# Two bounces through HBM stored in rows of 4096 bytes, and the first feed-forward weights loaded after them

**Profiler page.** The page is one execution under the profiler, slowest core; times in us unless marked ns, Lnnn a source line. Parts: engine busy times, 40 slices in busy tenths (PEclk is TensorE's granted clock), DMA queues, the critical chain, the costliest instruction groups (busy, mean ns, idle before and its releaser), DMA issues.

```text
span 923.2 us, 14552 instructions; the slowest of 8 cores (918.6 to 923.2 us)
## 1 busy us (share of the span) xinstructions
PE 770.8 (83%) x4515; PEld 386.2 (42%) x4584; DVE 495.1 (54%) x938; ACT 358.5 (39%) x590; POOL 396.7 (43%) x431
## 2 busy tenths in 40 slices
PE   1456667789869991669999999999999999999993
PEld 0233334354335581225544444444444444444441
DVE  5747976837799590326643433443443443443568
ACT  5878976442125445426642112112112112112354
POOL 3777994838899252000043333334233233333130
PEclk9978899899979996789999999999999999999998
DMA  8569875454359889785023240604105050330035
GB/s 242 136 195 239 184 175 120 87 76 59 58 77 100 82 170 150 187 241 183 1 32 60 35 58 0 92 1 70 22 6 87 1 92 1 43 49 1 24 136 206
DMA packets 71947, 87.20 MB, mean 94 GB/s; under 512 B 7584, under 2 KB 55840, under 8 KB 71872
## 3 DMA queue, kind: packets, MB, share of 16 engines
q1 hardware_dynamic: 56752, 66.18, 31.0%
q0 software_dynamic: 14400, 19.76, 14.6%
q10 hardware_dynamic: 720, 0.33, 0.1%
HBM read 86.56 MB, written 19.45 MB: 115 GB/s over the span
## 4 chain that ended last, share of the span: by engine, by line
PE 62%; issue 10%; DVE 9%; ACT 7%; POOL 6%; SPq 4%; DMA 3%; DVEq 0%; ACTq 0%; POOLq 0%
PE p_pb L515 24%; PE p_pb L532 22%; PE p_pb L488 6%; SPq L1483 4%; PE p_pb L365 2%; POOL s_yv L1398 2%; ACT s_zt L591 2%; PE p_pb L287 2%; POOL s_ct L1280 1%; POOL s_cw L1280 1%; DVE s_h L787 1%; PE p_pb L406 1%; ACT s_zt L596 1%; PE p_pb L416 1%; PE p_pb L417 1%
## 5 line engine op out<-in xcount | busy, mean ns | idle before, releaser
L787 DVE TENSOR_TENSOR s_h<-s_h,p_pb 128x512 f32<-128x512 f32 x288 | 194.9, 686 | 260.6 <-PE p_pb L532 248.0
L1280 POOL TENSOR_TENSOR s_hid<-s_rl 128x512 bf16<-128x512 f32 x128 | 132.9, 1042 | 362.8 <-ACT s_rl L756 362.8
L532 PE MATMUL p_pb<-s_w2c,s_hid 128*128 128x512 bf16 x1005 | 225.5, 379 | 4.0 <-DVE s_h L787 3.0
L515 PE MATMUL p_pb<-s_zf,s_w1c 128*128 128x512 bf16 x1002 | 224.9, 379 | 1.2
L756 ACT ACTIVATE s_rl<-p_pb 128x512 f32<-128x512 f32 x128 | 76.0, 596 | 327.4 <-PE p_pb L515 318.0
L532 PEld LDWEIGHTS p_pb<-s_w2c,s_hid 128*128 128x128 bf16 x1024 | 100.0, 98 | 124.6 <-issue 5.1
L515 PEld LDWEIGHTS p_pb<-s_zf,s_w1c 128*128 128x128 bf16 x1024 | 100.0, 98 | 120.2
L287 PE MATMUL p_pb<-s_zsl,s_winu 128*128 128x512 bf16 x243 | 67.6, 425 | 12.2 <-ACT s_ust L612 10.3
L365 PE MATMUL p_pb<-s_zsl,s_winv 128*128 128x512 bf16 x250 | 57.7, 387 | 6.5 <-DVE s_usc L997 4.8
L264 PE MATMUL p_pb<-s_ident,s_zt 128*128 128x128 bf16 (+1 forms) x264 | 25.0, 251 | 44.7 <-ACT s_zt L596 36.0
L596 ACT ACTIVATE s_zt<-s_xt,s_ss 128x1024 bf16<-128x1024 f32 (+1 forms) x33 | 38.0, 1152 | 16.9 <-POOL s_ss L1280 16.9
(11 more groups left out here) (195 smaller groups left out, 956.2 us busy)
## 6 DMA issues: line engine op xcount, KB each, us to landing
s_xt<-xl SPq DMA_DIRECT2D x32, 512.0 KB, 6.1
s_w1c<-w_ff POOLq DMA_DIRECT2D x8, 1024.0 KB, 11.9
s_w2c<-w_ff POOLq DMA_DIRECT2D x8, 1024.0 KB, 11.6
s_h<-xl SPq DMA_DIRECT2D x16, 512.0 KB, 12.3
out<-s_h SPq DMA_DIRECT2D x15, 512.0 KB, 2.6
s_wstv<-w_in SPq DMA_DIRECT2D x4, 1024.0 KB, 8.7
s_kf<-scr_rs SPq DMA_DIRECT2D x8, 384.0 KB, 18.3
s_wstu<-w_in SPq DMA_DIRECT2D x4, 512.0 KB, 11.0
```

Source lines behind the costliest of these rows:

```text
L515: mm = T.matmul(pb[(2 + f) % 4][:, :], w1c[fc % 2][:, k, f * 128:(f + 1) * 128], zf[:, k, b * 512:(b + 1) * 512], start=(k == 0), stop=(k ...
L532: mm = T.matmul(pb[4 + n % 4][:, :], hid[step % 2][:, f, ti * 128:(ti + 1) * 128], w2c[fc % 2][:, f, half * 512:(half + 1) * 512], start=( ...
L787: return V.tensor_tensor(o, a, b, op=op)
L1280: return G.tensor_tensor(o, a, b, op=op)
```

**Timings so far.**

| | us |
|---|---|
| runs shown | 923.36, 925.45, 1007.77 (median 925.45) |
| profiled execution, its own time | 924.35 |
| its span, first to last instruction, core 6, the slowest | 923.2 |
| spans of the eight cores | 918.6 to 923.2 |
| PE busy in the span | 770.8 |

**Task.**

```python
z = rms_norm(h) ; p = z @ w_in[layer]          # 1024 -> 1536
conv_v, conv_gate, ssm_u = p[..., :512], p[..., 512:1024], p[..., 1024:]
conv_out = silu(layer_norm(depthwise_conv31(conv_v * sigmoid(conv_gate))))
y = s5_forward(ssm_u) + s5_backward(ssm_u) + d_skip * ssm_u
y = gelu(y)
ssm_out = y * sigmoid(y @ glu_w + glu_b)       # 512 x 512
mixed = concatenate([conv_out, ssm_out], -1)
h = h + mixed @ w_out                          # 1024 x 1024
z = rms_norm(h)
h = h + square(relu(z @ w_ff1)) @ w_ff2        # 1024 -> 4096 -> 1024
```

**Patch.** In the write of a chunk, the 2048 elements that a partition holds go to HBM as one run of 4096 bytes, where they went as eight runs of 512 bytes, 64 KB apart. The read of one group still takes runs of 512 bytes, but its 16 partitions now begin 4096 bytes apart (they were 512 bytes apart), and the eight runs of one partition 64 KB apart (they were 8 KB apart). The bytes, the number of transfers and their waits stay. On GpSimd, both weight loads move behind a wait for the four chunks of `mixc`.

```diff
@@ gpsimd_program
-        G.wait_ge(*at("y_mm", (7, 1)))
+        for c in range(4):
+            G.wait_ge(*at("yc_in%d" % c))
         G.dma_start(out=w1c[0][:], in_=w1v[:, :, 0:512]).then_inc(*sig("w1_in0", 0, 16))
-        G.wait_ge(*at("silu", 15))
         G.dma_start(out=w2c[0][:], in_=w2v[0]).then_inc(*sig("w2_in0", 0, 16))
@@ sync_program
         def back_write(name, src, c):
-            S.dma_start(out=bass.AP(scr[name], c * 128 * 2048, [[256, 128], [128 * 256, 8], [1, 256]]), in_=src[:, 8 * c:8 * c + 8, :]).then_inc(*sig("%sw%d" % (name, c), None, 16))
+            S.dma_start(out=bass.AP(scr[name], c * 128 * 2048, [[2048, 128], [1, 2048]]), in_=src[:, 8 * c:8 * c + 8, :].rearrange("p g k -> p (g k)")).then_inc(*sig("%sw%d" % (name, c), None, 16))
 
         def back_read(name, c, dst):
             S.wait_ge(*at("%sw%d" % (name, c)))
             for gl in range(8):
                 S.dma_start(out=dst[16 * gl:16 * gl + 16, c, :].rearrange("p (t k) -> p t k", t=8),
-                            in_=bass.AP(scr[name], c * 128 * 2048 + gl * 128 * 256, [[256, 16], [16 * 256, 8], [1, 256]])).then_inc(*sig("%s_in%d" % (name, c), None, 16))
+                            in_=bass.AP(scr[name], c * 128 * 2048 + gl * 256, [[2048, 16], [16 * 2048, 8], [1, 256]])).then_inc(*sig("%s_in%d" % (name, c), None, 16))
```

**Outcome.** Change in run time: -1.5%.

| | us |
|---|---|
| before, median of 4 runs (range) | 925.33 (923.36 to 1007.77) |
| after, median of 4 runs (range) | 911.39 (910.17 to 912.01) |
| ratio, with its 95% interval | 0.985 (0.984 to 0.987) |
| forecast | 908.8, range 904 to 917 |

The change saves 13.9 us, 1.5%: inside 2%, and faster without doubt. The forecast was 15.6. In some executions the cores of one die show a lower granted clock and a longer span (0.83 against 0.95 in one of 1025 us); the ratios leave such executions out, 1007.77 us among them, and on the chip of the first three kernels with `h` early, where cores 0 to 3 were so every time, cores 4 to 7 alone are compared.

The account below looks back on a forecast made before the run. TensorE's late `outproj(0)`, held by bounces sharing DMA engines with weight loads, was taken as the bound. Starting it 16.6 us earlier, less 1.0 at `h` tile 1, took 15.6 from 924.35: 908.8 us, range 904 to 917.

Parts of the forecast that it names:

- The loads leave the bounces: SyncE's 16 reads of ys take 8.35 us instead of 19.29; first write of yc goes out 11.0 us earlier.
- The writes' rows: First yc write, in 4096-byte rows, lands in 3.3 us, between bounds of 2.6 and 3.9, instead of 7.92.
- the change doesn't do what it says: Rival: writes are still cut to 512 bytes, costing 0.6 us and the 1.0 credit; 910, no separate chance given.
- The credit for the stalls of the second reads: First yc read to `outproj(0)`: fewer write packets may shorten second reads; 1.0 us credited, half of three stalls.
- The gate is not next: Before `outproj(0)`: gate matmuls end at 376.6, sigmoids and products some 3.5 us later, all ahead of 384.1.
- The step costs nothing: Bounce reads with the new HBM step stay at 0.43 to 0.47 us each, DMA share 0.5 to 0.6.
- the slower rivals: Bounce reads slowed by the step: 915.5 us, chance 0.20; or slower than before, 935 at 1.0 us a read, 0.04.
- slower than before: Rival: bounce reads cost over 0.78 us each, so `outproj(0)` starts after 400.70; 935 us at 1.0; chance 0.04.
- The price at the tiles of h: After `outproj(0)` starts: weight loads share the engines with `h` tile 1, delaying `transposes2(0)` by 1.0 us, at most 3.
- if the loads come too late, 0: Case at `h` tile 1: the loads' traffic starts too late to share with it, so it loses 0 us.
- The sum: Whole kernel: 16.6 us earlier `outproj(0)` less 1.0 at `h` tile 1 gives 15.6 us saved, 908.8; chance 0.62.

Follow-up runs that it names:

- the first three kernels with `h` early: Changed kernel with `h` tiles 0 and 1 before yc 3's reads; then mixs products first; then Sqrt table early: 908.9, 904.7, 903.3 us mean span, cores 4 to 7.
- the wait alone: Kernel before with only the weight loads moved behind the bounces, writes still in 512-byte rows: 914.99 us, ratio 0.988.

**Why the prediction was right, step by step.**

**The loads leave the bounces: right.** The 16 reads were forecast at 8.35 us and took 8.65 on the mean (8.1 to 9.4); the first yc write comes 9.18 us behind write ys 3 where 8.9 was forecast. The forecast of 11.0 us for it was made on the slowest core, whose 19.86 us are more than the mean of 18.20, and in an execution where this stretch was long (see the sum).

**The writes' rows: right in place, too small in size.** The landing was put at 3.3 and is 3.2. But the share that the rows have in it was mis-sized. The prediction compared a single quiet write of 3.9 us and so gave the rows 0.6 us; with the wait alone the landing is 4.9, since two writes leave together, and the rows are worth 1.7 there. The last rival, "the change doesn't do what it says", is wrong by 5 us: a kernel with 512-byte writes was put at 910 and took 915.0. About half of that is the base, as for the forecast itself; the other half is that the rows are worth 2.6 to 3.6 us in all, not 0.6 and the credit of 1.0.

**The credit for the stalls of the second reads: wrong.** 1.0 us was credited. The second reads behind a write did fall from 1.07 to about 0.76 us, but a later read stalls longer (1.61 in the first block), and the whole stretch went from 21.34 to 21.25. With the wait alone, where the writes still have 1024 packets, the stretch is 21.0 us. The packets of the write do not set what SyncE loses there; what does was not found.

**The gate is not next: right.** Its 14.74 us of matmuls from 363.80 end at 378.5, and the last step before `outproj(0)` is still a wait of 3.67 us for `mixc`. Both starts at 1.2 GHz are there as expected: after the idle of 4.30 us the granted clock is 0.55 from 363.8 to 367 us, and after that of 3.67 us 0.50 from 386.4 to 390.2.

**The step costs nothing: right.** The reads go at 0.43 us each between stalls, and the same step taken away from `uc` left `uc` as slow. The bounces' own reads with the old step, 9.28 us for 16 against 8.65, are no faster either. With that the slower rivals (915.5, and slower than before) had no ground. The DMA share of 0.64 is a little above the 0.5 to 0.6 that was named.

**The price at the tiles of h: wrong.** 1.0 us was charged; the stretch became 0.2 us shorter, and moving the loads away altogether changed nothing. The step that failed is the start of the loads' traffic: it was put at 2.5 to 3.4 us after the issue, with 2.5 us of tile 1's traffic shared, and came after 4.1 to 5.6 us, when tile 1 had landed (cores 0, 2, 5 and 6) or up to 2.9 us before it; on no core had the loads over 7.5% of the engines between the start of `outproj(0)` and the first residual sum. The prediction had named this case, "if the loads come too late, 0". It is not that the loads are weak beside 4 KB rows: once they run they have 42.2% of the engines. The idle before `transposes2(0)`, put at 1 to 3 us, was 0 to 0.9. Before, beside 512-byte rows, the loads had 83.7% against 21.8%, with 1347 packets against 1257. The Trainium skill, "DMA: Bandwidth & Descriptors", on queues, rings and completion order, has the engines alternate packet by packet; the near equal counts agree, before and after (532 and 520). The queue with the larger packets then has the larger share: the tiles of `h` with 3.6 KB a packet against 1.0, before the loads with 1.25 against 0.45.

**The sum: 15.6 forecast, 15.6 in the profiled pair, 13.9 in the medians.** The credit and the price missed by about 1 us each, with opposite signs, and cancelled: that is luck, and so is the agreement of the pair. The sum took its terms from one execution of before, whose mean span was 920.9, the top of the range of 918.2 to 920.9 about a mean of 919.7. The kernel with another step for `uc` shows the old bounces beside the old loads a second time: w3 to `transposes2(0)` is 59.2 us there, not 61.6, and the 16 reads of ys take 15.9, not 17.6. Against 59.2 the change saves 13.2 us, beside 13.5 in the mean spans and 13.9 in the medians. The term that was too large is thus the company of the loads in the reads of ys, which differs from one execution to the next.

On the slowest cores the pair gives 14.3 us of span. Of these, 9.95 us are from write ys 3 to the first write of yc (19.86 to 9.91), 4.96 the landing, 0.61 the yc stretch, -0.11 the matmuls behind it, 0.1 the rest, and -1.20 is that write ys 3 came at 351.86 on core 7 and at 350.66 on core 6 before, a stretch that the change does not touch. The 2.6 us between 908.8 and 911.4 are the 1.7 by which the gain was smaller, and 1.0 by which the profiled execution of before, 924.35, lay below the median of 925.33. Two executions are few: that the base was long by chance is likely, not shown.

**What to carry to other kernels.**

Ask of every bulk load not when its data is needed but what is latency-bound at the time of its issue: here 2 MB that were due over 100 us later (issued at 350.87, first used at 464.51) cost 10 us, because they shared the engines with transfers of 512-byte packets. Take the price of such company from more than one execution: here it was 61.6 us in one and 59.2 in another. And where two waits end within 1 us of each other (the matmuls and `h` tile 1), price them as one, and count what an idle does to TensorE's clock: taking half of the matmuls away gave at most 1 us up to `transposes2(0)` and cost 2 behind it, moving tile 1 ahead delayed the reads and lost 4, both with the Sqrt table ahead gave about 2 us.

**What the runs showed of the hardware.**

- Writes from SBUF to HBM in rows of 4096 bytes ran mostly at 330 to 459 GB/s, in rows of 512 bytes at 256 to 338, on the same bytes and the same stage.
- Reads of 128 KB into 16 partitions each, one group of partitions after the other, stayed at 120 to 140 GB/s with all engines busy, while the 64 KB reads, issued every 0.47 us (0.43 and the gap, 139 GB/s), left them 64% busy with the writes among them.
- A weight load that GpSimd casts had 83.7% of the engines beside 512-byte packets and 42.2% beside 4 KB rows, in the windows shown, with nearly as many packets as the other queue in both. Its first packets came 4.1 to 5.6 us after its issue while the tiles of `h` had the engines.
- After an idle of 4.1 to 7.8 us TensorE ran at a granted clock of 0.50 (0.50 from 397.67 to 401.50 us on core 2, after 6.97 us), and the kernel behind it took 2 us longer.
- Beside the same loads, the reads of one core can take 9.2 us and those of another 16.0 (11.4 and 19.1 in another kernel); the cause was not found.
